# The first norms of a decoder layer in buffers of their own, and its modulation weights loaded by row blocks

### What does this kernel compute?

```python
# x (8, 2048, 1024) float32, c (8, 1024); one layer
mod = (silu(c) @ w_ada + b_ada)[:, None, :]
sh_m, sc_m, g_m, sh_f, sc_f, g_f = split(mod, 6, axis=-1)
h = rmsnorm(x, pre_mix_norm_w) * (1.0 + sc_m) + sh_m
# token_mixer: proj = h @ w_in, split into q, k, v, z, a, b, s_b, s_c, s_h
#   q, k, v: causal depthwise conv of width 4, SiLU; gated delta rule in chunks; norm * silu(z)
#   s_b * causal depthwise conv of width 3 of (s_c * s_h);  both parts @ w_out
y = token_mixer(h, w_in, ...)
x = x + g_m * rmsnorm(y, post_mix_norm_w)
h = rmsnorm(x, pre_ffn_norm_w) * (1.0 + sc_f) + sh_f
y = square(relu(h @ w_ff1)) @ w_ff2
x = x + g_f * rmsnorm(y, post_ffn_norm_w)
```

### Which lines change?

- Tiles 2 and 3 are normed into two accumulators of the convolution that are not yet in use (`xn_of`), and the second pair is turned into PSUM banks 2 and 3 (`turned`), so the first two pairs share nothing.
- In the list of steps, all four norms come first, then both turns, then both evictions.
- The first 2048 columns of `w_ada` are loaded as four blocks of 256 rows. TensorE sums the partial products of the blocks in one PSUM bank (`ada_first`); three blocks come before the turns in its order, the last after them. VectorE adds bias and weight only once all four are in.
- SyncE's queue loads x of the first four tiles ahead of most constants. x of tiles 4 to 7 is issued once the first block of `w_in` has landed; before, once the last block of `w_ada` had.
- GpSimd's two waits for small constants move from ahead of the first root to the first gate step.

```diff
...
                 ready.extend((now + 3, ("op", t, nh)) for nh in range(2))
-    ln_group(0, 0, 3)
-    tk.now += 22
     loads = [("load", 8 + i, 0, 0) for i in range(3)]
+    for t in range(GT):
+        for k in range(3):
+            tk.put(1, 2 * t + k, ("ln", t, 0, k))
+    for p in range(2):
+        tk.put(1, 10, ("ht", p, 0, 0))
+        tk.put(0, 12, ("ht", p, 0, 1))
+    tk.now += 13
     cur, since = None, 0
...
 ACC_USER = {n: key for key, n in ACC_USE.items()}
-T0_USE = [(_s[0], _s[1]) for _s in OA if (_s[0] == "ht" and _s[3] == 0) or (_s[0] == "dn" and _s[3] == 24) or (_s[0] == "lnb" and _s[3] == 7 and _s[1] % 2 == 0)]
-T1_USE = [(_s[0], _s[1]) for _s in OA if (_s[0] == "ht" and _s[3] == 0) or (_s[0] == "dn" and _s[3] == 2) or (_s[0] == "lnb" and _s[3] == 7 and _s[1] % 2 == 0)]
+T0_USE = [(_s[0], _s[1]) for _s in OA if (_s[0] == "ht" and _s[3] == 0 and _s[1] != 1) or (_s[0] == "dn" and _s[3] == 24) or (_s[0] == "lnb" and _s[3] == 7 and _s[1] % 2 == 0)]
+T1_USE = [(_s[0], _s[1]) for _s in OA if (_s[0] == "ht" and _s[3] == 0 and _s[1] != 1) or (_s[0] == "dn" and _s[3] == 2) or (_s[0] == "lnb" and _s[3] == 7 and _s[1] % 2 == 0)]
 SM_AT = {}
...
         bst = Arena(BS_BASE, 2048).alloc(2048, F32)
-        wst = [R3[:, i * 4096:(i + 1) * 4096].rearrange("p (k n) -> p k n", k=8) for i in range(4)]
+        wst = [R3[:, i * 4096:(i + 1) * 4096].rearrange("p (k n) -> p k n", k=2) for i in range(4)]
         o17 = R3.rearrange("p (k n) -> p k n", k=8)
...
         assert set_base + 5 * 4096 <= A_BASE + AA.cur
+
+        def xn_of(t):
+
+            return ACC[t % 2].bitcast(BF16) if t in (2, 3) else XN[t % 2]
+
+        def turned(p, side):
+
+            return pbanks[2 + side].bitcast(BF16) if p == 1 else ptbs[side]
         def x_of(t):
...
                 if n - 2 < 4:
-                    pe.wait_ge(ada_dve, ada_after[n - 2])
+                    pe.wait_ge(ada_dve, ada_after[3])
                     return pbanks[n % 2]
...
             def ada(j, ps):
-                stg = wst[j] if j < 4 else wst2[j % 2]
-                if j < 4:
-                    pe.wait_ge(wst_in[j], 16)
-                else:
-                    pe.wait_ge(wst2_in[j % 2], 16 * (j // 2 - 1))
+                stg = wst2[j % 2]
+                pe.wait_ge(wst2_in[j % 2], 16 * (j // 2 - 1))
                 if j // 2 in (2, 5):
...
                 i.then_inc(lb_pe, 1)
+            def ada_first(kp):
+
+                pe.wait_ge(wst_in[kp], 16)
+                for fb in range(16):
+                    for k in range(2):
+                        i = pe.matmul(pbanks[0][:, fb:fb + 1], lhsT=wst[kp][:, k, fb * 128:(fb + 1) * 128], rhs=cactb[:, 2 * kp + k:2 * kp + k + 1],
+                                      start=(kp == 0 and fb == 0 and k == 0), stop=(kp == 3 and k == 1), skip_group_check=True)
+                i.then_inc(ring_pe, 1)
+
             pe.wait_ge(cact_dve, 13)
-            for j in range(4):
-                if j >= 2:
-                    pe.wait_ge(ada_dve, ada_after[j - 2])
-                ada(j, pbanks[j % 2])
+            for kp in range(3):
+                ada_first(kp)
             for kind, idx, part, step in OA:
...
                     pe.wait_ge(ln_act, 4 * idx + 4)
-                    t_free(T0_USE, T0_USE.index(("ht", idx)), True)
-                    t_free(T1_USE, T1_USE.index(("ht", idx)), False)
+                    if idx != 1:
+                        t_free(T0_USE, T0_USE.index(("ht", idx)), True)
+                        t_free(T1_USE, T1_USE.index(("ht", idx)), False)
                     for a in range(2):
...
                             at = (kc % 4) * 256 + a * 128
-                            i = pe.transpose(ptbs[kc // 4][:, at:at + 128], XN[a][:, kc * 128:(kc + 1) * 128], ident)
+                            i = pe.transpose(turned(idx, kc // 4)[:, at:at + 128], xn_of(2 * idx + a)[:, kc * 128:(kc + 1) * 128], ident)
                     i.then_inc(ht_pe, 1)
+                    if idx == 1:
+                        ada_first(3)
                 elif kind == "gates":
...
                 if kind == "ln":
-                    sc, xn = SCOL[idx % 4], XN[idx % 2]
+                    sc, xn = SCOL[idx % 4], xn_of(idx)
                     if step == 0:
                         x_landed(act, idx)
-                        if idx >= 2:
+                        if idx >= 4:
                             act.wait_ge(ht_pe, idx // 2)
...
                     for kc in range(4):
-                        act.activation(out=hTs[g][:, kc, idx % 2 * 256:(idx % 2 + 1) * 256], in_=ptbs[0][:, kc * 256:(kc + 1) * 256], func=AF.Identity,
+                        act.activation(out=hTs[g][:, kc, idx % 2 * 256:(idx % 2 + 1) * 256], in_=turned(idx, 0)[:, kc * 256:(kc + 1) * 256], func=AF.Identity,
                                        bias=modc[:, 1, kc:kc + 1], scale=modc[:, 0, kc:kc + 1]).then_inc(hT_act, 1)
...
                 had = ada_after[j] - ADA_INC[vec]
-                dve.wait_ge(ring_pe, j + 1 if j < 4 else ring_done("ada", j, 0))
+                dve.wait_ge(ring_pe, 4 if j < 4 else ring_done("ada", j, 0))
                 if vec in (2, 5):
...
             for j in range(4):
-                ada(j, pbanks[j % 2])
+                ada(j, pbanks[0][:, 4 * j:4 * j + 4])
             for kind, idx, part, step in OA:
...
                     for kc in range(4, 8):
-                        dve.tensor_scalar(out=hTs[g][:, kc, idx % 2 * 256:(idx % 2 + 1) * 256], in0=ptbs[1][:, (kc - 4) * 256:(kc - 3) * 256],
+                        dve.tensor_scalar(out=hTs[g][:, kc, idx % 2 * 256:(idx % 2 + 1) * 256], in0=turned(idx, 1)[:, (kc - 4) * 256:(kc - 3) * 256],
                                           scalar1=modc[:, 0, kc:kc + 1], scalar2=modc[:, 1, kc:kc + 1], op0=ALU.mult, op1=ALU.add).then_inc(hT_dve, 1)
...
             for j in range(4):
-                pool.dma_start(out=wst[j], in_=wada_d[:, :, j * 512:(j + 1) * 512]).then_inc(wst_in[j], 16)
+                pool.dma_start(out=wst[j], in_=wada_d[:, 2 * j:2 * j + 2, 0:2048]).then_inc(wst_in[j], 16)
             pool.dma_start(out=wgate_s, in_=win_d[:, :, GATE_C0:GATE_C0 + 8]).then_inc(gate_in, 16)
...
             pool.memset(Sbf, 0.0).then_inc(s_set, 1)
-            pool.wait_ge(const_in[4], 16)
-            pool.tensor_copy(out=bias8[:, 0:4], in_=dtb).then_inc(coef_pool, 1)
-            pool.wait_ge(cact_dve, 1)
-            pool.tensor_copy(out=coef8[:, 0:4], in_=negA).then_inc(coef_pool, 1)
-            pool.wait_ge(coef_pool, 7)
+            pool.wait_ge(coef_pool, 5)
             pool.wait_ge(halo_set, 2)
...
                     if step == 0:
+                        if idx == 0:
+                            pool.wait_ge(const_in[4], 16)
+                            pool.tensor_copy(out=bias8[:, 0:4], in_=dtb).then_inc(coef_pool, 1)
+                            pool.wait_ge(cact_dve, 1)
+                            pool.tensor_copy(out=coef8[:, 0:4], in_=negA).then_inc(coef_pool, 1)
+                            pool.wait_ge(coef_pool, 7)
                         pool.wait_ge(sm_act, SM_AT[("gates", idx)])
...
                 sp.dma_start(out=x_of(t), in_=x_d[t * 128:(t + 1) * 128, :]).then_inc(signal, 16)
-            for i in (6, 5, 9, 10, 11, 0):
+            for i in (6, 5):
                 sp.dma_start(out=loads[i][0], in_=loads[i][1]).then_inc(const_in[i], 16)
...
                 load_x(t, xe_in[t // 2])
-            for i in (7, 4, 1, 3, 8, 2):
+            for i in (0, 9, 10, 11, 7, 4, 1, 3, 8, 2):
                 sp.dma_start(out=loads[i][0], in_=loads[i][1]).then_inc(const_in[i], 16)
-            sp.wait_ge(wst_in[3], 16)
+            sp.wait_ge(win_in[0], 16)
             for t in range(4, 8):
...
```

### What did one profiled run look like?

One profiled execution on the slowest core, in us unless ns is written; L12 is line 12 of the kernel. 1 busy time (PEld: TensorE's weight loads), 2 busy tenths in 40 slices (PEclk: granted clock), 3 DMA queues, 4 the chain that ended last, 5 costly groups with the idle time before them and its releaser, 6 DMA issues.

```text
span 1102.1 us, 21516 instructions; the slowest of 8 cores (1093.9 to 1102.1 us)
## 1 busy us (share of the span) xinstructions
PE 898.4 (82%) x6927; PEld 575.8 (52%) x7024; DVE 588.5 (53%) x1030; ACT 512.1 (46%) x1115; POOL 178.4 (16%) x401
## 2 busy tenths in 40 slices
PE   0265687786787877789878899999999999999996
PEld 0222455554444544445544466666566666666663
DVE  1067488665787777777775332534343434334322
ACT  1366577755776655665666323332323233232311
POOL 5023222311112121222310200100000000000000
PEclk9998799898899999999989999999999999999999
DMA  9999356346001002222950780202020201001000
GB/s 173 183 185 159 53 95 107 49 69 96 21 21 39 2 2 39 40 39 33 157 81 1 128 141 1 78 1 78 1 77 1 74 5 58 21 21 57 1 39 39
DMA packets 45323, 67.89 MB, mean 62 GB/s; under 512 B 4000, under 2 KB 33824, under 8 KB 45216
## 3 DMA queue, kind: packets, MB, share of 16 engines
q0 software_dynamic: 35424, 38.82, 25.2%
q1 hardware_dynamic: 9792, 27.70, 7.7%
HBM read 96.93 MB, written 8.39 MB: 96 GB/s over the span
## 4 chain that ended last, share of the span: by engine, by line
PE 55%; issue 13%; DVE 11%; ACT 11%; DMA 5%; POOL 3%; DVEq 1%; ACTq 0%; POOLq 0%
PE pb L931 17%; PE pb L950 13%; PE pb L772 11%; PE pb L784 4%; DMA arena<-w_ada 3%; DVE arena L1227 2%; POOL arena L1400 2%; DMA arena<-w_out 2%; ACT arena L968 2%; ACT arena L965 1%; PE pb L859 1%; ACT arena L1012 1%; PE pb L868 1%; PE pb L872 1%; DVE arena L1365 1%
## 5 line engine op out<-in xcount | busy, mean ns | idle before, releaser
L772 PE MATMUL pb<-arena 128*128 128x512 bf16 x846 | 232.7, 401 | 40.7 <-ACT arena L1012 23.3
L931 PE MATMUL pb<-arena 128*128 128x256 bf16 x2048 | 228.6, 273 | 1.8 <-DVE arena L1276 1.8
L950 PE MATMUL pb<-arena 128*128 128x512 bf16 x992 | 221.6, 379 | 1.7
L931 PEld LDWEIGHTS pb<-arena 128*128 128x128 bf16 x2048 | 200.3, 98 | 31.8 <-issue 2.2
L1114 ACT ACTIVATE arena<-pb 128x512 f32<-128x512 f32 x128 | 76.4, 597 | 258.1 <-PE pb L931 240.0
L1353 DVE TENSOR_TENSOR arena<-arena 128x512 bf16<-128x512 f32 x128 | 87.6, 691 | 175.5 <-ACT arena L1114 175.5
L950 PEld LDWEIGHTS pb<-arena 128*128 128x128 bf16 x1024 | 99.6, 98 | 110.9
L772 PEld LDWEIGHTS pb<-arena 128*128 128x128 bf16 x896 | 82.3, 102 | 112.3 <-issue 59.3
L1227 DVE SCALAR_TENSOR_TENSOR arena<-arena 128x512 f32<-128x512 f32 x144 | 107.9, 756 | 30.8 <-ACT arena L1012 26.2
L1398 POOL TENSOR_SCALAR arena<-arena 128x1 f32<-128x1 f32 x64 | 14.3, 223 | 502.7 <-ACT arena L965 196.9
L1309 DVE TENSOR_TENSOR arena<-pb,arena 128x512 bf16<-128x512 f32 x96 | 64.9, 684 | 24.2 <-PE pb L859 24.1
(11 more groups left out here) (161 smaller groups left out, 1177.1 us busy)
## 6 DMA issues: line engine op xcount, KB each, us to landing
arena<-x SPq DMA_DIRECT2D x32, 512.0 KB, 4.8
arena<-w_ff POOLq DMA_DIRECT2D x16, 1024.0 KB, 15.3
arena<-w_ada POOLq DMA_DIRECT2D x12, 1024.0 KB, 16.4
out<-arena SPq DMA_DIRECT2D x16, 512.0 KB, 2.6
arena<-w_in POOLq DMA_DIRECT2D x7, 1024.0 KB, 72.7
arena<-w_out POOLq DMA_DIRECT2D x2, 1024.0 KB, 15.0
arena<-b_ada SPq DMA_DIRECT2D x4, 256.0 KB, 8.8
arena<-w_post SPq DMA_DIRECT2D x2, 256.0 KB, 12.6
```

The source lines that it names most:

```text
L772: i = pe.matmul(ps, lhsT=lhsT, rhs=rhs, start=(kc == 0), stop=(kc == 7))
L931: i = pe.matmul(pbanks[n % 2][:, j * 256:(j + 1) * 256], lhsT=w[:, kc, c0:c0 + 128], rhs=yT[:, kc, g * 256:(g + 1) * 256], start=(kc == 0) ...
L950: i = pe.matmul(pbanks[2 + 2 * t + nh], lhsT=hidT[b % 2][:, f, t * 128:(t + 1) * 128], rhs=ff2_s[:, fc, nh * 512:(nh + 1) * 512], start=(f ...
```

### What were the times without the change?

| | us |
|---|---|
| median of 3 runs | 1104.58 (1103.46 to 1104.78) |
| profiled execution | 1103.68, span 1102.1 on core 4, cores 1093.9 to 1102.1 |
| PE busy | 898.4 (82%) |
| VectorE (DVE) busy | 588.5 (53%) |
| ScalarE (ACT) busy | 512.1 (46%) |
| GpSimd (POOL) busy | 178.4 (16%) |
| granted TensorE clock, mean of the cores | 0.960 to 0.967 |

### What did the forecast say?

The arrival of weights was taken to bound the start. 9 us won at the first q matmul, less 6 of ScalarE's wait, plus 1.5 caught up, nets some 4.5 us: 1100.2 us, range 1095 to 1103.5.

### What happened to the run time?

Run time stayed within half a per cent, down by 0.39%.

The changed kernel takes 1100.57 us (median of 6 runs, beside 1104.48 us for 6 runs of the kernel before). The ratio is 0.9961, 95% interval 0.9949 to 0.9973: 4.3 us faster, 3.0 to 5.6. The profiled execution took 1098.08 us, its span is 1096.5 us on core 2.

What follows compares the result with a forecast made beforehand.

Steps and rivals of the forecast that it cites:

- The norms and turns move into idle time, and the first q matmul comes 9 us earlier, at about 50.: Start: norms and turns of four tiles go ahead of the last w_ada block; first q matmul from 59.02 to about 50.
- The last block of w_ada lands about when it did, by bytes.: Start: last w_ada block, multiplied at 41.60 us before, should land about then, x of four tiles being already ahead of it.
- The 1.9 us put down for VectorE's adds: Behind the last w_ada block: VectorE's small adds, estimated at about 1.9 us from the time between the matmuls and the eviction.
- x of tiles 4 to 7 is issued at 49 and lands at 60 to 62; ScalarE stands some 6 us.: After the first q matmul: x, issued at 41.53 before, comes later; ScalarE stands before the projections' evictions some 6 us.
- 1 or 2 us of the wait are caught up.: Behind tile 4's square: VectorE is 85% busy soon after, so only 1 or 2 us of ScalarE's wait are regained.
- Nothing behind hangs on an absolute time.: Rest of the kernel: the net gain of some 4.5 us should reach the end.
- The slower outcome, row blocks crowding out x.: Shared DMA engines: larger row blocks make tile 4 land beyond 65, time about 1107; chance of slower 0.06.

### Why was the prediction right?

The prediction was 1100.2 us with a range of 1095 to 1103.5; the kernel takes 1100.57 us. The main cause of the measured 4 us is a gain of 10.6 us at the first q matmul (the first of the projections) less 6.7 us of ScalarE waiting for x of tile 4, whose load the change issues later. Moving the norms of tiles 4 to 7 six steps down the list, loads untouched, takes that wait out, and the kernel then takes 1094.66 us: ratio to before 0.9911, against 0.9961 for the changed kernel. The same move in a kernel whose ScalarE does not wait for x, with the norms' old order, gains nothing clear of the noise (1102.42 us against 1102.7), so it is the wait that it removes.

Point by point:

- **The norms and turns move into idle time, and the first q matmul comes 9 us earlier, at about 50.** Right in kind. It comes at 48.8 on the mean of the cores, from 59.3. The term was mis-sized by 1.6 us, for the reason of the next point.
- **The last block of w_ada lands about when it did, by bytes.** Wrong. It landed 3.0 us earlier (39.1 from 42.2). With column blocks put back alone it was at 43.0, and the kernel took 1102.67 us. Bytes were the wrong measure: the row blocks move the same bytes in packets of 2.1 KB instead of 0.9, at 106 to 108 us of one engine per MB instead of 119 to 122; with column blocks put back alone it was 116 to 119. Over the 4.2 MB of these blocks and 16 engines, 119 less 107 makes 3.1 us, an estimate that meets the 3.0. The 1.9 us put down for VectorE's adds were misread, too: in the kernel before that time is the turn of the first pair (42.45 to 44.32 on core 4), and the adds were over at 43.12. That the adds alone now take 1.4 us (41.55 to 42.98) and the sum stays near is luck. The gain at the q matmul was 10.6 us and not 9 + 3 + 0.5 because TensorE now waits there for the first block of `w_in`, 1.38 us on core 2 and up to 4.17 on core 7.
- **x of tiles 4 to 7 is issued at 49 and lands at 60 to 62; ScalarE stands some 6 us.** Right. Issued at 49.40, landed at 60.79, and a wait of 6.66 us on core 2 and 6.0 to 7.7 on the others. The step that carried this was to follow a load that the change only postpones to the engine that takes its steps in turn.
- **1 or 2 us of the wait are caught up.** Wrong: none was. From the square of tile 4 to the gates of the second group it is 49.9 us, and was 50.1. On core 2 VectorE was busy for 4.27 of the 10 us from 60 on and for 9.82 of the next 10. From 70 to 80 us it was busy for 8.9 to 10.0 us on the eight cores, and for 7.9 to 8.5 before. A VectorE that had no room left fits this, but no run tests it. The two errors, 1.6 and 1.5 us, and 0.7 us more of wait nearly cancelled: 9 - 6 + 1.5 = 4.5 was forecast, 10.6 - 6.7 = 3.9 was measured. That the total came out so close is luck.
- **Nothing behind hangs on an absolute time.** Right. The time less the start of the second group's gates is 990.6 us before and after, and lies between 989.2 and 991.0 in the six other kernels that were run.
- **The slower outcome, row blocks crowding out x.** The forecast had the row blocks hold up x of tile 4 until beyond 65 us. That could not happen: the last row block is in at about 39 us, and x of tile 4 is issued only at 49, beside `w_in`, and took 11.8 us to land, 12.7 before. It did happen to tile 0 where four small constants stood ahead of x again: it was squared at 30.7 instead of 14.7 (means of the cores), and the first q matmul came at 56. The change avoids that by putting x first.

What the three parts are worth: the norms' new order, taken away alone, leaves 1102.7 us (ratio 0.9987, 0.9966 to 1.0009), and the row blocks, taken away alone, leave 1102.67 us (0.998, 0.9966 to 0.9995). Each is worth 2 to 3 us behind the wait for x, by ratios whose intervals overlap with the changed kernel's, although the new order wins 7.5 us at the first q matmul; with the norms of tiles 4 to 7 moved in both, and so no wait for x in either, its worth is 1102.42 - 1094.66 = 7.8 us, 7.4 by the ratios. The later issue of x is worth nothing: issued as early as before, x no longer makes ScalarE wait, but the first block of `w_in` lands 6 us later and the kernel takes 1101.04 us (0.9963). Here the DMA engines were full, and one load's early landing was paid for by another's late one; moving the consumer in its engine's order cost nothing.

What stays open: the differences of about 2 us between single kernels have intervals that overlap, so their sizes rest on the marks in the traces more than on the times. What the order of SyncE's queue is worth in time is not settled either: with the old order the kernel took 1102.88 us, ratio 0.9965 (0.9937 to 0.9994). That a larger packet of the weights takes a larger share from x is an inference from the times at which tile 0 is squared: with x at the head of its queue 12.3 us by column blocks and 14.7 by row blocks, and behind four small constants 17.6 and 30.7. The Trainium skill's page "DMA: Bandwidth & Descriptors", section "Queues, rings and completion order", says that each DMA engine goes round its queues packet by packet; these times fit that, but the form of a block changes the number of its packets together with their size, and no run varied the packet size alone.

### What carries over to other kernels?

When a change pulls work ahead, list the loads whose consumers come right behind it, and where each consumer stands in its engine's fixed order; the first that lands late sets the gain, and the cheapest cure may be to move that consumer down the list rather than its load up. Where the DMA engines are full, as here, issuing one load earlier can take the time from its neighbour: with x of tiles 4 to 7 issued 9 us earlier, the first block of `w_in` landed 6 us later. A mark late in the ramp (here the second group's gates) reads a start-up change on all cores in one profile, down to differences of 2 us that the times can hardly tell; it is one execution, though, so the times decide whether such a difference is real.

### What did the runs show of the hardware that was not expected?

- A load's place in its queue can cost far more than the delay of its issue. Issued 2.1 to 2.6 us later, behind four small constants and against row-block weights, the first x tile was squared some 16 us later, on all eight cores (29.9 to 32.0 us, against 14.1 to 15.5). It is not the place alone: in the same place beside column blocks, in the kernel before, it was squared at 16.9 to 18.3.
- TensorE's granted clock fell while it stood behind ScalarE. Two stretches, in columns us, PE, PEld, DVE, ACT, POOL, PEclk, DMA share, GB/s, of core 4 before and then of core 2 of the changed kernel:

```profile
60.00:70.00 10.00, 7.09 (x31) 2.76 (x30) 4.88 (x7) 7.04 (x12) 2.93 (x8) 1.00 1.13 149
63.00:66.00 3.00, 2.94 (x15) 1.20 (x13) 2.12 (x3) 2.09 (x4) 1.30 (x3) 1.00 1.17 162
```

```profile
60.00:70.00 10.00, 5.22 (x16) 1.75 (x16) 4.27 (x6) 7.57 (x13) 3.55 (x9) 0.70 1.09 201
63.00:66.00 3.00, 2.86 (x7) 1.04 (x8) 1.62 (x3) 2.93 (x5) 0.66 (x3) 0.50 1.11 207
```

  From 63 to 66 us the granted clock is 0.50 to 0.53 on all eight cores, the level of 1.2 GHz, where the kernel before has 1.00, the level of 2.4 GHz. On core 2 TensorE had stood since 56.3 us when it fell, at about 59.2. Standing does not always bring this: in the kernel before TensorE stood for 9.08 us, up to 53.39, and the clock read 1.00. Behind the wait 8 matmuls from 63.14 on took 3.33 us, 0.42 each, and 8 from 66.98 on, at 1.00 again, took 1.89, 0.24 each. The clock need not be the whole of that difference, since the first five matmuls from 59.02 on in the kernel before took 0.43 each with 1.00 granted. It is also not shown that the 1.4 us cost anything: from 60.79 to 68.40 ScalarE waits for no other engine but GpSimd (1.57 us), so it never stood for these matmuls.
- The same `w_in` block landed at different times on different cores of one execution: 47.6 to 53.3 us with the norms of tiles 4 to 7 moved. A margin of 1 or 2 us against a load, read on a single core, is within that spread.
